# A fourth key buffer, an earlier point for w_o and one reordered merge block in a hybrid decoder layer

### What is the reference?

```python
h = rms_norm(x)                                   # for prompts and samples
q, k, v, bg, cg, xc, ga, gb = split(h @ w_in)     # 8 heads x 64; 3 x 512; 2 x 1024
z = q.k / 8 + bias_h                              # strictly causal
log_beta, log_1m = log_sigmoid(z), log_sigmoid(-z)
w = exp(log_beta + exclusive_suffix_sum(log_1m))  # stick-breaking attention
o = sum_s w[s] v[s]                               # samples: k, v = cache[page_table]
y = bg * conv3(cg * xc)                           # short causal convolution
m = sigmoid(ga) * (o @ w_att_out) + sigmoid(gb) * (y @ w_conv_out)
x = x + m @ w_o
x = x + (silu(n @ w_gate) * (n @ w_up)) @ w_down  # n = rms_norm(x)
y_out = rms_norm(x)
```

### What does the change do?

The key buffers become four. The fourth takes the place of the second `e_t` tile, so `e_t` is one tile and each first exponential waits for the logarithm before it. Gathers are issued three chunks ahead instead of two; the mapping of chunk to buffer is shifted for the second pair, whose first two gathers (`Kpre`) are issued ahead of the first softmax, into the two buffers that it leaves alone. The pieces of w_o are issued from the first softmax on, one a step, also in steps that issue a piece of w_m. In the first merge (c = 0) the branches of block 0 stand before the gates of block 1, and one transpose (`kt` 15) moves from before the first gates to behind them.

```diff
@@ -183,7 +183,7 @@
         S0 = Region(arena, OTR.start, GTR.end)
         Q0 = Region(arena, QT.start, QT.end)
         NX = 7
-        xt = [S0.take([128, D]) for _ in range(3)] + [Q0.take([128, D])] + kch
+        xt = [S0.take([128, D]) for _ in range(3)] + [Q0.take([128, D])] + kch[0:3]
         xn = [S0.take([128, D], BF16) for _ in range(2)]
         cgt = [S0.take([128, 512]) for _ in range(2)] + [Q0.take([128, 512]) for _ in range(2)]
 
@@ -192,7 +192,8 @@
         v_sb = KV.take([128, NT, 512], BF16)
         qT = [QT.take([128, 4, 512], BF16) for _ in range(2)]
         oF = OF.take([128, 4, 512])
-        e_t = [ATT.take([128, 2, 512]) for _ in range(2)]
+        e_t = ATT.take([128, 2, 512])
+        kch.append(ATT.take([128, TK * 512]))
         sp_t = [ATT.take([128, 2, 512], BF16) for _ in range(2)]
         w_t = [ATT.take([128, 2, 512], BF16) for _ in range(3)]
         ef_t = [ATT.take([128, 512]) for _ in range(2)]
@@ -356,7 +357,7 @@
         def proj(c):
             if c == 3:
 
-                return proj_in_order(c)[:-4] + [("g", "q", 3, n) for n in range(1, 4)] + [("g", "kt", 15)]
+                return proj_in_order(c)[:-4] + [("g", "q", 3, n) for n in range(1, 4)]
             return proj_in_order(c)
 
         def proj_in_order(c):
@@ -385,7 +386,10 @@
                         + [("i", "wm", n // 8, n % 8)] * (n < 32))
 
             out += gates(0)
-            for dm in range(1, 8):
+            if c == 0:
+
+                out += branches(0) + gates(1)
+            for dm in range(2 if c == 0 else 1, 8):
                 out += gates(dm) + branches(dm - 1)
             out += [("i", "xm", c, 0), ("i", "xm", c, 1)] + branches(7)
             for tl in range(4):
@@ -497,7 +501,7 @@
         def soft_steps(pr):
             return [("soft", pr, 0), ("soft", pr, 1), ("soft", pr, 2), ("us", pr)] + [("soft", pr, n) for n in (3, 4, 5)]
 
-        dec += [("Kend", 0)] + soft_steps(0) + [("qb", 1)]
+        dec += [("Kend", 0), ("Kpre", 1)] + soft_steps(0) + [("qb", 1)]
         dec += [("K", 1, ch) for ch in range(NCH)] + [("Kend", 1)] + soft_steps(1) + samples_v(1)
 
         val0 = samples_v(0)
@@ -538,12 +542,12 @@
                     m0 = merge(0)
                     own = m0.index(("i", "sg", 0, 0)) + 1
                     fill += proj(2) + [("i", "wm", 0, 0)] + proj(3) + [("i", "wm", 0, 1)] + m0[:own]
-                    fill += [("i", "wm", 0, 2)] + m0[own:] + merge(1) + merge(2)
+                    fill += [("g", "kt", 15), ("i", "wm", 0, 2)] + m0[own:] + merge(1) + merge(2)
             if dec and dec[0][0] == "K":
                 sample_item(dec.pop(0))
             if trickle:
                 emit(*trickle.pop(0))
-            elif wo_pieces:
+            if wo_pieces and dec[0][0] != "K":
                 emit(*wo_pieces.pop(0))
             emit("tri", s)
             if closes(s):
@@ -774,6 +778,10 @@
         def f_row0(hh, tl):
             return hh * 1024 + tl * 128 if tl < 8 else T
 
+
+        def k_buf(j):
+
+            return (j + 2 * (j // NCH)) % 4
 
         def k_product(j):
 
@@ -1117,12 +1125,12 @@
                     act.wait_ge(*all_drained("yc_made"))
                     act.wait_ge(conv_out, 16 * 2)
                 act.wait_ge(z_done, s + 1)
-                if s >= 2:
-                    act.wait_ge(sp_made, s - 1)
+                if s >= 1:
+                    act.wait_ge(sp_made, s)
                 if is_meta(s):
-                    act.activation(e_t[s % 2][:, 0, :], pz(s)[:, 0, :], AF.Exp, bias=sbbm).then_inc(e_made, 1)
+                    act.activation(e_t[:, 0, :], pz(s)[:, 0, :], AF.Exp, bias=sbbm).then_inc(e_made, 1)
                 else:
-                    act.activation(e_t[s % 2][:, :, cols(s):512], pz(s)[:, :, cols(s):512], AF.Exp,
+                    act.activation(e_t[:, :, cols(s):512], pz(s)[:, :, cols(s):512], AF.Exp,
                                    bias=sbb[:, h:h + 1]).then_inc(e_made, 1)
 
             def att_ln(s):
@@ -1132,9 +1140,9 @@
                     if rounds_before(s) > 0:
                         act.wait_ge(carried, rounds_before(s))
                 if is_meta(s):
-                    act.activation(sp_t[s % 2][:, 0, :], e_t[s % 2][:, 0, :], AF.Ln, bias=1.0).then_inc(sp_made, 1)
+                    act.activation(sp_t[s % 2][:, 0, :], e_t[:, 0, :], AF.Ln, bias=1.0).then_inc(sp_made, 1)
                 else:
-                    act.activation(sp_t[s % 2][:, :, cols(s):512], e_t[s % 2][:, :, cols(s):512], AF.Ln,
+                    act.activation(sp_t[s % 2][:, :, cols(s):512], e_t[:, :, cols(s):512], AF.Ln,
                                    bias=1.0).then_inc(sp_made, 1)
 
             def att_exp3(s):
@@ -1288,8 +1296,8 @@
                 dve.tensor_tensor(o[:, t0:512], out[:, t0:512], o[:, t0:512], ALU.add).then_inc(up, 1)
 
             def k_multiply(j):
-                k3 = kch[j % 3].rearrange("p (t n) -> p t n", t=TK)
-                dve.wait_ge(k_land[j % 3], 16 * (j // 3 + 1))
+                k3 = kch[k_buf(j)].rearrange("p (t n) -> p t n", t=TK)
+                dve.wait_ge(k_land[k_buf(j)], 16 * (j // 4 + 1))
                 dve.tensor_tensor(k3, k3, qb_t.unsqueeze(1).broadcast_to([128, TK, 512]),
                                   ALU.mult).then_inc(kv_multiplied, 1)
 
@@ -1299,7 +1307,7 @@
                     dve.wait_ge(*all_drained("yc_made"))
                 dve.wait_ge(*k_product(j))
                 dve.tensor_reduce(z_t[:, :, ch * TK:(ch + 1) * TK].rearrange("p h t -> p t h"),
-                                  kch[j % 3].rearrange("p (t h d) -> p t h d", t=TK, h=8), AX.X,
+                                  kch[k_buf(j)].rearrange("p (t h d) -> p t h d", t=TK, h=8), AX.X,
                                   ALU.add).then_inc(k_reduced, 1)
 
             def soft(pr, part_):
@@ -1578,9 +1586,16 @@
 
             def gather_k(pr, ch):
                 j = pr * NCH + ch
-                if j >= 3:
-                    pool.wait_ge(k_reduced, j - 2)
-                gather(kch[j % 3], k_land[j % 3], ck_in, pr, ch)
+                if ch >= 4 or j < 4:
+                    prev = j - 4
+                else:
+                    prev = j - 2 if ch < 2 else j - 6
+                if prev >= 0:
+                    pool.wait_ge(k_reduced, prev + 1)
+                if j == 3:
+                    pool.wait_ge(*all_drained("yc_made"))
+                    pool.wait_ge(conv_out, 16 * 2)
+                gather(kch[k_buf(j)], k_land[k_buf(j)], ck_in, pr, ch)
 
             pool.dma_start(out=cb, in_=cb_in).then_inc(cb_land, 16)
             pool.memset(wz_all, 0.0).then_inc(wz_zeroed, 1)
@@ -1616,21 +1631,26 @@
                     if pr == 0:
                         pool.wait_ge(idx_made, 1)
                         pool.wait_ge(scaled, 17)
+                        gather_k(pr, 0)
+                        gather_k(pr, 1)
+                        gather_k(pr, 2)
                     else:
                         pool.wait_ge(wz_made, 1)
-                    gather_k(pr, 0)
-                    gather_k(pr, 1)
+                        gather_k(pr, 2)
                     pool.wait_ge(*drained("qb", pr))
+                elif kd == "Kpre":
+                    gather_k(1, 0)
+                    gather_k(1, 1)
                 elif kd == "K":
                     pr, ch = it[1:]
                     j = pr * NCH + ch
                     if ch % 2 == 0:
-                        k3 = kch[j % 3].rearrange("p (t n) -> p t n", t=TK)
-                        pool.wait_ge(k_land[j % 3], 16 * (j // 3 + 1))
+                        k3 = kch[k_buf(j)].rearrange("p (t n) -> p t n", t=TK)
+                        pool.wait_ge(k_land[k_buf(j)], 16 * (j // 4 + 1))
                         pool.tensor_tensor(k3, k3, qb_t.unsqueeze(1).broadcast_to([128, TK, 512]),
                                            ALU.mult).then_inc(k_multiplied, 1)
-                    if ch + 2 < NCH:
-                        gather_k(pr, ch + 2)
+                    if ch + 3 < NCH:
+                        gather_k(pr, ch + 3)
                 elif kd == "vg":
                     pr, q = it[1:]
                     nb = len(vbuf[pr])
```

More of the change, by code:

```diff
@@ L750, in build_program @@
                                                             sem("k_reduced"))
-        k_land = [sem("k_land%d" % i) for i in range(3)]
+        k_land = [sem("k_land%d" % i) for i in range(4)]
         v_land = [[sem("v_land%d%d" % (pr, i)) for i in range(len(vbuf[pr]))] for pr in range(2)]
```

### What did one profiled run look like?

One profiled execution on the slowest core, in us unless ns is written; L12 is line 12 of the kernel. 1 busy time (PEld: TensorE's weight loads), 2 busy tenths in 40 slices (PEclk: granted clock), 3 DMA queues, 4 the chain that ended last, 5 costly groups with the idle time before them and its releaser, 6 DMA issues.

```text
span 1589.2 us, 22158 instructions; the slowest of 8 cores (1563.7 to 1589.2 us)
## 1 busy us (share of the span) xinstructions
PE 1336.0 (84%) x6852; PEld 521.4 (33%) x6852; DVE 780.3 (49%) x1250; ACT 739.8 (47%) x968; POOL 465.9 (29%) x411
## 2 busy tenths in 40 slices
PE   3989888886787578777778787699979899999998
PEld 2434322222222122222222222343434444444443
DVE  5765577675555367665565434542321344222132
ACT  3421567875777478675578775421111222111111
POOL 1001668674534456555551222011201000000000
PEclk9999989997888799888888898899989999999999
DMA  9722546565766898768863598744998353443131
GB/s 213 144 82 74 164 148 195 168 195 132 178 133 168 203 257 212 202 165 251 212 176 90 111 205 175 217 122 107 196 178 156 67 159 120 80 72 63 26 106 67
DMA packets 65559, 238.06 MB, mean 150 GB/s; under 512 B 8278, under 2 KB 8534, under 8 KB 61222
## 3 DMA queue, kind: packets, MB, share of 16 engines
q0 software_dynamic: 39744, 145.41, 43.4%
q1 hardware_dynamic: 25702, 91.24, 16.9%
HBM read 280.15 MB, written 34.74 MB: 198 GB/s over the span
## 4 chain that ended last, share of the span: by engine, by line
PE 57%; DMA 17%; issue 9%; DVE 8%; ACT 4%; POOL 4%; SPq 1%; DVEq 0%; ACTq 0%; POOLq 0%
PE ps L993 19%; PE ps L998 10%; DMA arena<-cache_k,arena 10%; PE ps L971 7%; PE ps L946 4%; PE ps L1031 3%; PE ps L1048 3%; PE ps L974 3%; POOL arena L1630 2%; PE ps L1064 2%; PE ps L932 2%; DMA arena<-x 2%; DMA arena<-w_gu 2%; PE ps L938 1%; DMA arena<-x1s 1%
## 5 line engine op out<-in xcount | busy, mean ns | idle before, releaser
L993 PE MATMUL ps<-arena 128*128 128x512 bf16 (+1 forms) x1760 | 318.1, 338 | 8.8 <-DMA arena<-w_gu 8.8
L971 PE MATMUL ps<-arena 128*128 128x512 bf16 x768 | 212.4, 419 | 75.3 <-DVE arena L1472 37.3
L1125 ACT ACTIVATE arena<-ps,arena 128x1024 f32<-128x1024 f32 (+1 forms) x160 | 164.5, 1028 | 185.3 <-PE ps L1031 116.6
L993 PEld LDWEIGHTS ps<-arena 128*128 128x128 bf16 x1760 | 146.8, 98 | 177.1 <-issue 13.8
L1249 ACT ACTIVATE arena<-ps 128x512 f32<-128x512 f32 (+1 forms) x110 | 56.3, 512 | 286.8 <-PE ps L993 286.8
L1510 DVE TENSOR_TENSOR arena<-ps,arena 128x512 bf16<-128x512 f32 (+1 forms) x110 | 62.6, 584 | 254.4 <-PE ps L993 251.6
L1152 ACT ACTIVATE arena<-ps,arena 128x1024 bf16<-128x1024 f32 (+1 forms) x160 | 164.9, 1031 | 25.3 <-PE ps L1049 24.3
L1572 POOL DMA_INDIRECT arena<-cache_k,arena x128 | 141.8, 1108 | 113.3 <-DVE arena L1301 85.4
L1301 DVE TENSOR_REDUCE arena<-arena 128x16 f32<-128x1024 f32 x128 | 155.1, 1213 | 40.4 <-POOL arena L1630 40.1
L1630 POOL TENSOR_TENSOR arena<-arena 128x1024 f32<-128x1024 f32 x64 | 150.9, 2359 | 64.1 <-DMA arena<-cache_k,arena 63.0
L998 PE MATMUL ps<-arena 128*128 128x512 bf16 (+1 forms) x748 | 163.2, 379 | 0.0
(11 more groups left out here) (143 smaller groups left out, 1449.8 us busy)
## 6 DMA issues: line engine op xcount, KB each, us to landing
arena<-w_gu POOLq DMA_DIRECT2D x22, 1024.0 KB, 8.2
arena<-wmb SPq DMA_DIRECT2D x24, 768.0 KB
arena<-x SPq DMA_DIRECT2D x32, 512.0 KB, 10.8
arena<-x1s SPq DMA_DIRECT2D x32, 512.0 KB, 6.0
x1s<-arena SPq DMA_DIRECT2D x16, 512.0 KB
y<-arena SPq DMA_DIRECT2D x16, 512.0 KB, 3.6
arena<-w_m POOLq DMA_DIRECT2D x24, 256.0 KB
wmb<-arena SPq DMA_DIRECT2D x8, 768.0 KB, 6.6
```

The lines of the kernel that those rows point to most:

```text
L971: return pe.matmul(out, w[:, off + n, :], rhs[:, n, :], start=st, stop=sp_)
L993: return pe.matmul(out[:, 0:nn], w[:, 0 if kd == "fg" else 1, n, (f % 2) * 128:(f % 2) * 128 + 128], h2[:, n, c0:c0 + nn], start=st, stop=sp_)
L1125: act.activation(e_t[s % 2][:, :, cols(s):512], pz(s)[:, :, cols(s):512], AF.Exp, bias=sbb[:, h:h + 1]).then_inc(e_made, 1)
```

### How fast was the old version?

| what | value |
|---|---|
| time of the profiled execution | 1590.76 us |
| its span (slowest core; cores 1563.7 to 1589.2 us) | 1589.2 us |
| busy: PE, DVE, ACT, POOL | 84%, 49%, 47%, 29% |
| granted TensorE clock, 200 to 300 us / 500 to 600 / 700 to 800 / 1300 to 1400 | 0.91 / 0.83 / 0.82 / 1.00 |
| DMA engines busy, 200 to 300 us / 300 to 500 / 500 to 600 / 600 to 800 | 53% / 62% / 86% / 75 to 77% |
| chain that ended last, by engine | PE 57%, DMA 17%, issue 9%, DVE 8%, ACT 4%, POOL 4% |
| first and last key gather issued | 159.5 us, 832.1 us |
| pieces of w_o issued; first O matmul | 435.8 to 520.6 us; 531.9 us |
| scans of the first and of the last softmax | from 459.2 us; to 867.7 us |

### Did it help?

The kernel now takes 1551.84 us, the median of 4 runs (1549.43 to 1555.76), against 1603.23 us, the median of 4 runs (1590.71, 1592.14, 1614.32 and 1693.6 us), of the kernel before. So about 39 us are gained. The profiled execution has a span of 1551.1 us. The code is the same work in another order, so the lines have moved: L1125 of before is L1133 now (first exponential), L1137 is L1145 (logarithm), L971 is L979 (gates and branches), L974 is L982 (output O), L1572 is L1580 (key gather), L1630 is L1650 (GpSimd's key multiply), L1293 is L1301 (VectorE's), L1301 is L1309 (the reduction), L1673 is L1693 (GpSimd's last sum of a merge block).

What follows compares the result with a forecast made beforehand. It took gathered key chunks to end last most often from about 165 to 975 us, no engine being full. 40 + 6 + 10 + 5 - 14, about 47 us off runs near 1600 us, gave 1553 us, range 1510 to 1598 us.

Steps and rivals of the forecast that it cites:

- w_o: At the first softmax: loading w_o there removes TensorE's single 19.5 us stop; 10 us counted.
- the single tile: At first exponentials: with one e_t tile each waits for the logarithm before it; some 70 pay, about 14 us lost.
- three streams of work: From about 165 to 975 us: prompt's attention, projections and merge, and samples' key chunks run in step, no engine full.
- the buffer's term: In the key gathers: 40 us for lead, 6 us for two early gathers, less 14 us for one e_t tile.
- the longer lead: At key gathers: issued three chunks ahead, not two, they save half of 83 us of engine waits, about 40 us.
- two gathers ahead of the softmax: Before the first softmax: the second pair's first two gathers start there and save one longest stop, 6 us.
- The price of 0.2 us at a place: At a first exponential behind a logarithm: a strict wait costs perhaps 0.2 us, from neighbours starting 0.95 us apart.
- the discount: At TensorE's 19.5 us stop for w_o: only 10 us counted, because the keys also catch up in that stop.
- The reordered merge: In the first merge: early branches free the first merge weights sooner, perhaps 5 us of the 21.0 us at w_m.
- The strongest way to the other side: At gathers: DMA rate limits, the wait only moves, values and weights land later, e_t paid in full; about 1610 us.

### Why the prediction came out right, and which of its terms were wrong

The forecast was 1553 us and the kernel takes 1551.84 us. That they agree to about 1 us is partly luck: the forecast took 47 us off a base near 1600 us, while the kernel before took about 1591 us in the executions that are compared, and 39 us came off. The main cause of the measured gain is the fourth buffer for the samples' keys: alone, with the single tile for the exponentials that pays for its memory, it took the kernel to 0.9731 of the time before (0.968 to 0.9783), about 43 us of 1594, while the whole change gave 0.9754. The other two parts, w_o alone (0.993) and the merge order alone (1.0091), bring the product to 0.9751.

- **What bounded the stage.** The forecast read a coupling of three streams of work in which a gathered key chunk ends last most often, 10% of the chain. That the key chunks bound the stage holds: one more buffer for them took off 43 us. With it and a lead of three chunks the gather leaves the largest entries of the chain, and the 83 us that GpSimd and VectorE stood waiting for keys to land, from 200 to 960 us, fall to 2.6 us. But the landing was not all of it, as the third point shows.
- **The size of the buffer's term.** It counted 40 us for the longer lead and 6 us for two gathers ahead of the softmax, less 14 us for the single tile, 32 us together; 43 us were measured. The part of it that was measured by itself is the single tile, and it was counted much too high. The price of 0.2 us at a place was near by luck: it was read from a pair 0.95 us apart whose first instruction (L1223) belongs to the merge's gates and is no logarithm. A logarithm and the exponential directly behind it started 1.01 us apart in the median and start 1.16 us apart with one tile, so 0.15 us. The count was guessed as 70 places. The traces of the kernel before have 18 to 21 on a core where the exponential starts within 0.15 us of the logarithm's end, and with the single tile alone the kernel took 1.001 of the time (0.9987 to 1.0032).
- **Why the buffer helps.** The forecast gave the gain to the lead, gathers issued three chunks ahead instead of two. With four buffers but a lead of only two, the time is still 0.9782 (0.9736 to 0.9829), though GpSimd's wait for landed keys is back at 57.8 us. With that lead the extra buffer lets GpSimd issue the gather without waiting for VectorE's last reduction: that wait falls from 84.3 us to 13.4 us. With the lead of three chunks it does not fall (111.9 us), and the wait for keys does. So what pays is one more chunk of slack in a loop of gather, multiply and reduction that runs over GpSimd, the DMA engines and VectorE. The forecast read only one of the two waits that close this loop. "Perfetto Trace Analysis" of the Trainium skill (Optimization Strategy) says that a gap which keeps repeating on the engine that should be full can mean that there is no room for the next tile to be allocated, and names the number of buffers. The traces show such gaps on GpSimd, which is 29% busy and is not that engine: from 200 to 960 us it waited 31 times for keys and 40 times for a free buffer, and one more buffer paid.
- **Where it helps.** It expected most of the wait for keys to go from 200 to 500 us, where the DMA engines are 53 to 62% busy, and only a part from 500 to 800 us, at 75 to 86%. The wait went in both, and most of the time was won in the second. With the buffer alone the prompt's attention is 4.8 us ahead at step 56 of its 164, about 400 us, and 41.2 us ahead at the last; 25.6 us of that come between steps 112 and 144, about 700 to 880 us, where the DMA engines were 77% busy from 700 to 800 us. A key chunk took longer to land there: on core 0 of the kernel before 5.1 us in the median from 200 to 500 us and 6.6 us from 700 to 850. The longer lead pays less early on: with the fourth buffer and a lead of two chunks the attention is 10.9 us ahead at step 56 and 39.3 us at the last step, so what pays early is rather the gather that need not wait for the reduction. These step times are of one execution each. A busy share of 77% was no limit: from 700 to 800 us the engines went from 212 to 225 GB/s in the changed kernel and to 239 GB/s with the buffer alone.
- **w_o.** Ten us were counted of a stop of 19.5 us, and loading w_o early alone gave 0.993 (0.9905 to 0.9955), 11 us. The reason given for the discount, that the keys catch up in that stop, was not tested. What the trace shows is a second wait behind the first: GpSimd's last sum of the merge, queued behind a key multiply and a gather, still holds TensorE for 5.69 us.
- **The reordered merge.** This term had the wrong sign and was off by most, almost 20 us. It was to free the first merge weights sooner and bring 5 us; alone it costs, 1.0091 of the time (1.0064 to 1.0119), 14.5 us, and without it the changed kernel takes 1540.11 us, 0.9676. With the reordering alone TensorE stands 7.32, 6.41 and 6.69 us at the merge weights between 396 and 450 us, where on the same core four stops took 5.16, 2.56, 1.90 and 2.20 us. The timeline shows why a tile that is free sooner need not be full sooner: its refill is issued in small pieces, one a step, by GpSimd, which stands 7.63 us behind a key buffer first. No run tested that by itself.
- **The strongest way to the other side**, gathers limited by the DMA engines' rate and a time of about 1610 us, did not come true: the wait for keys did not move to the DMA queue, the rate rose.

The time came out because misses cancelled: the buffer with its tile was 11 us better than counted, the reordering almost 20 us worse, and the base from which the sum was taken was put about 8 us too high.

What stays open: how much of the buffer's 43 us is due to the two gathers ahead of the softmax, which was not tried apart (from step 64 to 80, the steps around it, the buffer alone gains 10.0 us), which of the two edits in the merge order costs more, and how much of the gain is the clock. For the same 6852 matmul records TensorE's busy time fell from 1336.0 to 1324.7 us on the slowest cores, for which the forecast had no term.

### What carries over to other kernels?

When a ring of buffers runs over several engines, look at both waits that close it, the consumer's for the landing and the producer's for a free buffer; if both are large, try one more buffer; here it paid at a DMA share near 80%. A price per place is only half a term: read it from the very pair of instructions that the change makes wait, and count the places where nothing else is waited for. Before consuming weights earlier, look at who issues their loads and what that engine stands behind.

### What did the runs show of the hardware?

- VectorE's key multiply reads two operands from SBUF. Its median stayed at 1.22 us (1217 ns before, 1216 ns after), but on the slowest core the mean of the 64 rose from 1276 to 1361 ns and the longest from 1647 to 2286 ns; on two other cores of the changed kernel the longest took over 4600 ns. The traces say which ones grew. On the slowest core of the changed kernel 8 of the 64 ran beside a compute instruction of GpSimd for over 0.1 us and took 1878 ns on average, where before only one did (1460 ns). The 52 that ran beside GpSimd's issue of a DMA instead took 1293 ns, and the 4 that ran beside nothing of it 1218 ns. "SBUF — State Buffer" of the Trainium skill (Who interferes with whom) states that a VectorE instruction with two inputs in SBUF contends with a GpSimd instruction that reads SBUF. The longer times agree with it. The price is small, 81.6 us of busy time becoming 87.1.
- The granted clock rose where the waits went: from 700 to 800 us it was 0.82 of the upper level (2.4 GHz) before and 0.89 after, with TensorE busy 78.10 and then 83.03 us.
